# Hybrid SSD/attention block on 8 cores: convolutions, transposes and q/k norms beside other units, and an earlier SSD decay matrix

**Profile.** One profiled execution on the slowest core, in us unless ns is written; L12 is line 12 of the kernel. 1 busy time (PEld: TensorE's weight loads), 2 busy tenths in 40 slices (PEclk: granted clock), 3 DMA queues, 4 the chain that ended last, 5 costly groups with the idle time before them and its releaser, 6 DMA issues.

```text
span 811.5 us, 9547 instructions; the slowest of 8 cores (807.0 to 811.5 us)
## 1 busy us (share of the span) xinstructions
PE 741.4 (91%) x3321; PEld 476.9 (59%) x3321; DVE 637.0 (78%) x770; ACT 520.2 (64%) x629; POOL 0.2 (0%) x4
## 2 busy tenths in 40 slices
PE   4999999889999999999988999999999997977688
PEld 3677667577667777776545555555555554533344
DVE  5867466977776655547988999999999999987776
ACT  6735545633365553646789777778777777866664
POOL 0000000000000000000000000000000000000000
PEclk9999999989999999999999999999999999999999
DMA  8976444444544347999999999999999999999995
GB/s 266 317 174 190 151 147 125 136 139 144 168 149 169 110 156 269 327 331 331 331 338 326 314 334 325 337 330 332 336 328 340 328 339 318 341 334 334 322 322 190
DMA packets 60138, 215.04 MB, mean 265 GB/s; under 512 B 6974, under 2 KB 7102, under 8 KB 60024
## 3 DMA queue, kind: packets, MB, share of 16 engines
q1 hardware_dynamic: 58112, 210.92, 78.3%
q10 hardware_dynamic: 1978, 3.51, 2.0%
HBM read 213.14 MB, written 1.13 MB: 264 GB/s over the span
## 4 chain that ended last, share of the span: by engine, by line
PE 62%; DMA 14%; DVE 14%; issue 6%; ACT 4%; SPq 0%; DVEq 0%; ACTq 0%
PE ps L472 16%; PE ps L474 15%; PE ps L473 15%; DVE wlo L1106 8%; PE ps L506 5%; DMA raw<-w_all 5%; DMA late<-w_all 5%; PE ps L508 4%; DMA work<-w_all 2%; DMA work<-xT 2%; ACT whi L810 2%; PE ps L574 2%; PE ps L682 1%; PE ps L653 1%; PE ps L768 1%
## 5 line engine op out<-in xcount | busy, mean ns | idle before, releaser
L1106 DVE TENSOR_TENSOR wlo<-raw,whi 128x1024 fp32r<-128x1024 f32 x174 | 210.7, 1222 | 91.1 <-ACT whi L810 90.2
L810 ACT ACTIVATE whi<-raw 128x1024 fp32r<-128x1024 f32 x174 | 182.5, 1055 | 137.1 <-PE ps L474 125.1
L1106 DVE TENSOR_TENSOR wlo<-late,whi 128x1024 fp32r<-128x1024 f32 x150 | 179.5, 1221 | 21.7 <-ACT whi L810 20.7
L810 ACT ACTIVATE whi<-late 128x1024 fp32r<-128x1024 f32 x150 | 156.6, 1055 | 39.5 <-PE ps L474 23.9
L1106 DVE TENSOR_TENSOR wlo<-work,whi 128x1024 fp32r<-128x1024 f32 x69 | 83.6, 1221 | 22.7 <-ACT whi L810 22.4
L472 PE MATMUL ps<-whi,hhi 128*128 128x512 f32 (+3 forms) x256 | 101.1, 395 | 0.0
L474 PE MATMUL ps<-whi,hlo 128*128 128x512 f32 (+3 forms) x256 | 99.3, 388 | 0.0
L473 PE MATMUL ps<-wlo,hhi 128*128 128x512 f32 (+3 forms) x256 | 99.1, 387 | 0.0
L810 ACT ACTIVATE whi<-work 128x1024 fp32r<-128x1024 f32 x69 | 72.5, 1055 | 29.1 <-PE ps L474 21.5
L472 PE MATMUL ps<-whi,work_r 128*66 128x512 f32 x176 | 70.8, 402 | 16.2 <-DVE wlo L1106 15.5
L472 PE MATMUL ps<-hhi,whi 128*128 128x512 f32 x176 | 72.7, 413 | 12.6 <-DVE wlo L1106 11.8
(11 more groups left out here) (225 smaller groups left out, 909.6 us busy)
## 6 DMA issues: line engine op xcount, KB each, us to landing
raw<-w_all SPq DMA_DIRECT2D x174, 512.0 KB, 9.2
late<-w_all SPq DMA_DIRECT2D x150, 512.0 KB, 14.9
work<-w_all SPq DMA_DIRECT2D x69, 512.0 KB, 15.0
work<-xT SPq DMA_DIRECT2D x8, 512.0 KB, 13.2
work<-bias_rows ACTq DMA_DIRECT2D x16, 66.0 KB
bias_rows<-work ACTq DMA_DIRECT2D x1, 595.0 KB
work<-x_own ACTq DMA_DIRECT2D x1, 528.0 KB
late<-w_all SPq DMA_DIRECT2D x2, 256.0 KB, 18.0
```

The source lines that it names most:

```text
L810: A(whi[:, n % NW, :], raw_slot(n), ACT.Copy).then_inc(hi_ready, 1)
L1106: V.tensor_tensor(wlo[:, n % NW, :], raw_slot(n), whi[:, n % NW, :].bitcast(F32), ALU.subtract).then_inc(lo_ready, 1)
```

**Starting point.**

| what | us |
|---|---|
| median of 3 runs (lowest, highest) | 814.25 (813.47, 854.28) |
| the profiled run | 813.31 |
| its longest span (core 5) | 811.5 |
| its shortest span (core 1) | 807.0 |
| busy on core 5: TensorE, VectorE, ScalarE | 741.4, 637.0, 520.2 |
| moved by core 5's transfers | 215.04 MB |

**Task.**

```
def ssd_mixer(z, xbc, dt_raw, conv_w, conv_b, dt_bias, a_log, d_skip, norm_g):
    xbc = jax.nn.silu(causal_dwconv(xbc, conv_w) + conv_b)      # width 4, channels x, B, C
    dt = jax.nn.softplus(dt_raw + dt_bias)
    y = ssd_chunked_scan(xh, dt, a_head, bm, cm) + xh * d_skip
    y = rmsnorm(y * jax.nn.silu(z), norm_g)                     # by group
def ssd_chunked_scan(xh, dt, a_head, bm, cm):
    seg = a_cs[:, :, :, None] - a_cs[:, :, None, :]
    lmat = jnp.exp(jnp.where(tril, seg, -jnp.inf))              # the decay matrix
    y_diag = jnp.einsum('bclsg,bclsgr,bcsgrp->bclgrp', cb, lmat, x_c)
    chunk_states = jnp.einsum('bclgn,bclgr,bclgrp->bcgrpn', b_c, decay_to_end, x_c)
    y_off = jnp.einsum('bclgn,bcgrpn,bclgr->bclgrp', c_c, h_prev, jnp.exp(a_cs))
def dsa_mixer(q, k, v, q_idx, k_idx, w_idx, q_norm, k_norm, rel_bias):
    q, k = rmsnorm(q by head, q_norm), rmsnorm(k by head, k_norm)
    score = sum_h w_idx * relu(q_idx . k_idx)                   # causal
    _, sel = lax.top_k(score, top_k)                            # 128 keys of each query
    out = softmax(q . k_sel * scale + bias) @ v_sel
```

**Change tried.** The decay matrix is made in the k stage (sides 24, 26 and 27 in place of 69 to 74), in memory that later holds y. The squares of k go to two buffers in turn, ahead of copy 34 in ScalarE's queue, with the table of Ln and Exp loaded once. The products of k with the root come after a top-k pair in side 31. Convolutions, transposes, scalings and state products of the xs tiles move to other sides, C·B to 57 and 59. In the loads, the freed places move by two numbers (`conv`), and `seg` by two and three.

```
-FRESH += [(86, ("conv", 0)), (87, ("conv", 1)), (88, ("conv", 2)), (90, ("seg", 0)), (91, ("seg", 1))]
-FRESH += [(93, ("h", 0)), (94, ("h", 8)), (96, ("h", 1)), (97, ("h", 9)), (99, ("diag", 0)), ...
+FRESH += [(88, ("conv", 0)), (89, ("conv", 1)), (90, ("conv", 2)), (92, ("seg", 0)), (94, ("seg", 1))]
+FRESH += [(93, ("h", 0)), (95, ("h", 8)), (96, ("h", 1)), (97, ("h", 9)), (99, ("diag", 0)), ...
...
-XPAD = [35, 41, 46, 52, 58, 63, 67, 71]
-XSILU = [37, 42, 48, 54, 60, 64, 68, 74]
-XTR = [37, 42, 48, 54, 60, 64, 68, 74]
-XDD = [38, 43, 49, 55, 61, 65, 69, 75]
-XSTATE = [39, 44, 50, 56, 62, 66, 70, 76]
+XPAD = [38, 43, 49, 55, 61, 65, 69, 73]
+XSILU = [41, 46, 53, 58, 63, 67, 71, 75]
+XTR = [42, 48, 54, 60, 64, 68, 72, 76]
+XDD = [43, 49, 55, 61, 65, 69, 73, 77]
+XSTATE = [44, 50, 56, 62, 66, 70, 74, 77]
...
-TOP = {25: 1, 27: 1, 28: 2, 29: 2, 34: 2, 37: 2, 40: 2, 42: 2, 45: 1, 48: 1}
+TOP = {25: 1, 27: 1, 28: 2, 29: 2, 31: 1, 34: 2, 37: 2, 40: 1, 42: 2, 45: 1, 48: 1}
-SEG = [(0, 7, 4), (7, 14, 5), (14, 16, 4)]
+SEG = [(0, 7, 4), (7, 14, 5), (14, 16, 6)]
...
+        with ExitStack() as r:
+            seg_t, gmat_t = (r.enter_context(nc.sbuf_tensor(name, [P, KT, OWN], F32)) for name in ("seg_t", "gmat_t"))
         yhi = sb("yhi", [P, KT, OWN], F32R)
...
-        nsq = wk(R3, 512)
+        nsq = wk(R3 + 1552, 1024).rearrange("p (s t) -> p s t", s=2)
...
                         if kind == "v" and c == 2:
-                            pe.wait_ge(seg_exp, 3)
+                            pe.wait_ge(att_pt, HEADS)
...
+                if n == 26:
+                    pe.wait_ge(segl_ready, 1)
+                    pe.wait_ge(idx_relu, HEADS)
+                    for h0, h1, b in SEG:
+                        for h in range(h0, h1):
+                            ins = M(bank(b, OWN, c0=(h - h0) * OWN, n=OWN), seg_l[:, h, :], C("triu", OWN), start=True, stop=True)
+                    ins.then_inc(seg_ready, 1)
                 if n == 32:
                     pe.wait_ge(qk_norm, 1)
-                    pe.wait_ge(qi_copied, 1)
+                    pe.wait_ge(seg_exp, 3)
...
-                if n == 70:
-                    pe.wait_ge(segl_ready, 1)
-                    pe.wait_ge(att_log, HEADS)
-                    segments(0)
+                if n == 57:
                     pe.wait_ge(c_silu, 2)
...
-                if n == 73:
-                    pe.wait_ge(seg_exp, 1)
-                    pe.wait_ge(att_pt, HEADS)
-                    segments(1)
-                    segments(2)
-                if n == 77:
+                if n == 79:
                     pe.wait_ge(state_ready, 8)
...
                 if n == 29:
                     sc.wait_ge(qk_ss, 1)
-                    rsqrt(qrs, qss, 1.0 / HD, qk_r0)
+                    rsqrt(qrs, qss, 1.0 / HD, qk_r0, load=False)
...
-                if n == 31:
+                if n == 30:
+                    sc.wait_ge(idx_acc, HEADS)
                     for c in range(NCH):
                         wait_read(sc, "k", 0, c)
-                        if c:
-                            sc.wait_ge(qk_ss, c + 1)
-                        A(nsq, ktok[:, c, :], ACT.Square).then_inc(qk_sq, 1)
+                        if c >= 2:
+                            sc.wait_ge(qk_ss, c)
+                        A(nsq[:, c % 2, :], ktok[:, c, :], ACT.Square).then_inc(qk_sq, 1)
+                if n == 31:
                     sc.wait_ge(qk_ss, NCH + 1)
-                    rsqrt(krs, kss, 1.0 / HD, qk_r0)
-                for p in (2 * (n - 37) // 3, 2 * (n - 37) // 3 + 1) if n in (37, 40) else ():
+                    rsqrt(krs, kss, 1.0 / HD, qk_r0, load=False)
+                for p in (n - 36, n - 35) if n in (36, 38) else ():
...
+                if n == 27:
+                    sc.wait_ge(seg_ready, 1)
+                    nc.scalar.preload_act_table_set("natural_log_exp_and_others")
+                    for h0, h1, b in SEG:
+                        A(gmat[:, h0:h1, :], bank(b, OWN, n=(h1 - h0) * OWN).rearrange("p (h t) -> p h t", t=OWN), ACT.Exp).then_inc(seg_exp, 1)
...
-                if n == 31:
+                if n == 30:
                     ve.wait_ge(qk_r0, 1)
                     ch_.link(newton(qrs, qnt, qss, HD))
...
+                if n == 31:
+                    ve.wait_ge(qk_r0, 2)
+                    ch_.link(newton(krs, knt, kss, HD))
+                    for c in range(NCH):
+                        ins = V.tensor_tensor(heads(ktok[:, c, :]), heads(ktok[:, c, :]), across(krs[:, 8 * c:8 * c + 8], HD), ALU.mult)
+                    ins.then_inc(qk_norm, 1)
...
-                if n == 69:
+                if n == 24:
                     V.tensor_tensor(seg_l, C("strict", OWN).unsqueeze(1).to_broadcast([OWN, SSD_HEADS, OWN]),
-                if n == 72:
+                if n == 59:
                     ve.wait_ge(cb_ready, 1)
-                if n == 76:
+                if n == 70:
                     ve.wait_ge(seg_exp, 3)
-                if n == 78:
+                if n == 80:
                     ve.wait_ge(yoff_ready, 1)
-                if n == 79:
+                if n == 80:
                     ve.wait_ge(yoff_done, 1)
```

More of the change, by code:

```diff
@@ L132 @@
 FRESH = [(n, ("raw", n)) for n in range(NRAW)]
-FRESH += [(86, ("conv", 0)), (87, ("conv", 1)), (88, ("conv", 2)), (90, ("seg", 0)), (91, ("seg", 1))]
-FRESH += [(93, ("h", 0)), (94, ("h", 8)), (96, ("h", 1)), (97, ("h", 9)), (99, ("diag", 0)), (102, ("h", 2)), (103, ("h", 10)), (105, ("z", 0))]
+FRESH += [(88, ("conv", 0)), (89, ("conv", 1)), (90, ("conv", 2)), (92, ("seg", 0)), (94, ("seg", 1))]
+FRESH += [(93, ("h", 0)), (95, ("h", 8)), (96, ("h", 1)), (97, ("h", 9)), (99, ("diag", 0)), (102, ("h", 2)), (103, ("h", 10)), (105, ("z", 0))]
 FRESH += [(108, ("h", 3)), (109, ("h", 11)), (113, ("h", 4)), (114, ("h", 12)), (118, ("h", 5)), (119, ("h", 13))]
@@ L272, in hybrid_block @@
         zs = [wk(R2 + at, 512, OWN).rearrange("p (t n) -> p t n", t=4) for at in (4360, 4872)]
-        gmat, seg_l = (wk(R2 + at, 16 * OWN, OWN).rearrange("p (h t) -> p h t", t=OWN) for at in (0, 1568))
+        seg_l, gmat = seg_t[0:OWN, :, :], gmat_t[0:OWN, :, :]
         schs = wk(R2 + 1056, 512, SCW).rearrange("p (t n) -> p t n", t=4)
@@ L689, in side @@
                         pe.wait_ge(xs_copied, t)
-                        if t == 7:
+                        if t == 3:
                             pe.wait_ge(cbm_ready, 1)
@@ L703, in side @@
                     ins.then_inc(c_tr, 1)
-                if n == 70:
-                    pe.wait_ge(segl_ready, 1)
-                    pe.wait_ge(att_log, HEADS)
-                    segments(0)
+                if n == 57:
                     pe.wait_ge(c_silu, 2)
                     pe.wait_ge(b_own, 2)
-                    pe.wait_ge(xdd_ready, 7)
-                    pe.wait_ge(xs_copied, 7)
+                    pe.wait_ge(xdd_ready, 3)
+                    pe.wait_ge(xs_copied, 3)
                     for g in range(2):
@@ L776, in side @@
                     fold_down(j - 1)
[L778 to L782, removed]
             def fold_down(g):
@@ L915, in side @@
                     A(ctok, bank(b, CW, n=2 * P), ACT.Copy).then_inc(bank_read[b], 1)
-                if n == 74:
-                    exponents(1)
-                    exponents(2)
+                if n == 27:
[3 more added lines that the diff above has]
+                        A(gmat[:, h0:h1, :], bank(b, OWN, n=(h1 - h0) * OWN).rearrange("p (h t) -> p h t", t=OWN), ACT.Exp).then_inc(seg_exp, 1)
                 if n in (10, 17):
@@ L959, in side @@
                     A(zs[g], bank(b, OWN).rearrange("p (t n) -> p t n", t=4), ACT.Silu, scale=rt_own).then_inc(bank_read[b], 1)
-                if n == 71:
-                    exponents(0)
                 if n == 74:
@@ L1033, in side @@
                     store(sc, j - 1)
-            def exponents(part):
-                sc.wait_ge(seg_ready, part + 1)
-                h0, h1, b = SEG[part]
-                A(gmat[:, h0:h1, :], bank(b, OWN, n=(h1 - h0) * OWN).rearrange("p (h t) -> p h t", t=OWN), ACT.Exp).then_inc(seg_exp, 1)
             def read_down(g):
@@ L1190, in side @@
                     V.tensor_tensor(heads(qtok), heads(qtok), across(qrs, HD), ALU.mult).then_inc(qk_norm, 1)
-                if n == 31:
+                if n == 30:
                     for c in range(NCH):
                         ve.wait_ge(qk_sq, c + 2)
-                        V.reduce_sum(kss[:, 8 * c:8 * c + 8], heads(nsq), axis=AX.X).then_inc(qk_ss, 1)
-                    ve.wait_ge(qk_r0, 2)
-                    ch_.link(newton(krs, knt, kss, HD))
-                    for c in range(NCH):
-                        ins = V.tensor_tensor(heads(ktok[:, c, :]), heads(ktok[:, c, :]), across(krs[:, 8 * c:8 * c + 8], HD), ALU.mult)
-                    ins.then_inc(qk_norm, 1)
+                        V.reduce_sum(kss[:, 8 * c:8 * c + 8], heads(nsq[:, c % 2, :]), axis=AX.X).then_inc(qk_ss, 1)
```

**Estimate beforehand.** Bound: when the weight stream becomes dense, and the bytes left then. Core 4: 9.1 − 0.3 − 0.1 − 1.3 − 0.7 = 6.7, giving 801.9; core 5, 9.5, giving 802.0; plus 1.8 is 803.8, taken as 804.0; range 800.5 to 811.

**Effect.** Run time went down by 1.1%.

| | before | after |
|---|---|---|
| median of the runs, us | 814.18 | 805.2 (802.65 to 805.51, 4 runs) |
| ratio, 95% interval | | 0.9886 (0.986 to 0.9911) |
| profiled run | 813.31 | 802.65 |
| longest and shortest span | 811.5, 807.0 | 800.9, 797.6 |

The time lies 1.2 above the forecast of 804.0 and inside the range. One run of the kernel before (854.28) fell into a slower state of the chip, and such runs are left out of every ratio here. The profile shows which steps of the sum hold; the experiments show that the sum came out for a reason other than the one given.

A forecast was written before the change was run, and what follows sets the result against it.

The forecast's parts named there:

- The holes: Five TensorE pauses between 144 and 206 us, 8.44 us idle, counted as 9.1; all were to go.
- the clock: Core 5's granted clock, 0.70 from 160 to 170 us behind the third hole; full clock was to save 2.8 us.
- the new waits: TensorE pauses the change would add: 0.3 us at unit 34, 1.3 in unit 74 for bank 0; 0.1 left at side 44.
- So the end is set by the moment at which the weight stream becomes dense: Only time saved before the weight loads run densely counts; three loads into freed memory at 306.40 us mark it.
- The 0.7 for the stream: Load 92 was to land 0.7 us later than TensorE's gain would give; bounds 0 and 2.4.
- no gain, no loss: Moving the decay matrix's 32 small matmuls to side 26: 1.9 us paid earlier instead of later, net zero.
- The first hole is gone: TensorE's 1.54 us wait for normalised keys was to vanish, VectorE finishing k's products at 146, before unit 34 ends at 147.
- half: Rival: short handovers at sides 44, 50, 72 keep 1 to 2 us each; 806.5 to 811 us, chance 0.15.
- no gain: Rival: TensorE gains but the weight loads start no earlier; 811 to 816.5 us, chance 0.09.
- slower: Rival: a long wait at unit 34 behind the squares and sums also lowers the clock; over 816.5 us, chance 0.04.
- the late SiLU: Rival: a pause behind ScalarE's table load makes TensorE wait 1.0 us before side 72's transposes; 805.0 us, chance 0.03.
- more: Rival: the bank wait, two small waits and the stream's loss don't come; under 801 us, chance 0.04.

The follow-up runs named there:

- e2_old_loads: Changed kernel with the loads into freed memory back at their old numbers, on a slower chip; ratio to the kernel before 0.9952 (0.9935 to 0.997).
- e1: Changed kernel with the last padded convolution one side earlier, 72 instead of 73, on a slower chip; ratio to the kernel before 0.9884 (0.9869 to 0.9899).
- e4: Changed kernel with 22 more matmuls (5.1 us) in TensorE's side 178, on a slower chip; ratio to the kernel before 0.9886 (0.9866 to 0.9905).

**Why the prediction was right, and where it was not.**

- **The holes, the clock, the order of work:** right. None of the five holes is left, the clock is full, and the new waits are 0.3 and 1.3 as worked out, and 0.25 where 0.1 was left. TensorE's gain was 7.4 by the sum for core 4 (without the stream's 0.7) and 7.87 by the trace; for core 5 10.2 and 10.68.
- **"So the end is set by the moment at which the weight stream becomes dense" and "A microsecond saved after that moment is worth nothing": the step that failed.** A delay of 5.07 us, 80 to 90 us after that moment, should have cost nothing; the last whole load lands 4.0 later in the kernel before and 5.0 later in the changed one. What binds, but for the slower chip, is the number of slots up to about 460 us, and with it computation. The view that shows it, the time from issue to landing by stretch, was not read; the share of busy transfers over 300 us was taken for it. That the time came out near the forecast all the same is luck: the change moved the start of the stream by 8.1 and the computation by 8.8, so either bound gives almost the same gain.
- **The 0.7 for the stream:** about right in size (load 92 gained 7.6 and load 110 8.1, against 8.8 of computation), and wrong as a term of the sum, since a late stream catches up before the slots run out. The profiled run came out 1.15 below the sum's 803.8; that 0.7 and half a microsecond of TensorE would make it up, but single cores came out 1.4 (core 4) and 2.9 (core 5) below, and on core 5 about 0.9 of that lies ahead of load 30, where it lost the clock before and not after.
- **The decay matrix "no gain, no loss":** it costs 0.8. The sum took the pause in unit 74 as fixed, and the matmuls at their old place in side 73 would have stood in it.
- **"The first hole is gone" by 1.7:** the norms alone are worth 1.0.
- **"The cores within 2 us of each other":** they are 3.3 apart. From the issue of load 30 to the first load into freed memory all eight agree within 0.11 (204.20 to 204.31); the rest is the clock between 70 and 90 and the transfers' pace by core.
- **The rivals:** half, no gain, slower and the late SiLU did not come. Of the fourth, more, one part came: the loss of the stream did not reach the end. None of them names the slots.
- **What stays open:** why the timed runs lie 2.5 above the profiled one. The clock between 70 and 90 takes about 1.5 from other cores in each run, which could be most of it; that was not tried. Nor was the start of the stream moved by itself on the chip of the result: the loads' old numbers alone (`e2_old_loads`) were tried on the slower chip.

No version beat the change by more than its measurement: the convolution one side earlier gives 1.0 on TensorE, and the earlier loads nothing beside it.

**What to carry to other kernels.**

A stream that prefetches through a ring of slots has two ways to be late: it starts late, or its slots come free late. Take the time from issue to landing in each stretch: where it is near that of a single load (5.2 against 3.1 to 3.7 here), suspect that computation sets the pace through the slots, whatever the share of busy transfers says over a longer stretch. A delay of known length ahead of that place settles it. And before a piece of work is called neutral to move, ask which wait it fills where it stands.

**What was not expected of the hardware.**

- The pace of the stream differs between chips: 1.61 us a load on the one of `e1` to `e4`, 1.59 in the other groups of runs, and the kernel before took 819.0 there against 814 to 815 in three of the others. That is enough to change which bound binds.
- A pause of 3.1 us (2.95 idle) at one place was followed by a lower granted clock on three of eight cores in the kernel before (0, 5 and 7) and on four with the old convolutions (1, 5, 6 and 7): 0.66 to 0.83 between 160 and 170 us. A pause of 3.5 was followed by it on all eight. Behind the pause 3 to 14 matmuls go at about 0.43 a step instead of 0.23.
- Where the granted clock was 0.81 from 700 us on (core 0 with the delay in side 116), the last whole load came no later for it, 698.48 against a mean of 698.95, but the span ended 11.2 behind it, against 9.0 at full clock.
